# Attention scores of a hybrid decoder layer: zero-padded 128-row keys against 64-row keys

## What was changed

The keys are no longer padded. `kT` has two tiles, one for each branch, as they come out of the transposes, and a score matmul takes the 64 rows that belong to its head: partitions 0 to 63 for even heads, 64 to 127 for odd ones. `kcg` has one tile instead of two. DVE's two clears go. On ACT four half-height copies of keys become two full-height ones, and two copies of compressed keys become one. The four heads of `cmp_scores` share one PSUM bank; they are now done in the order 0, 2, 1, 3, and TensorE waits in the middle for its own heads 0 and 2 (`cs_half`), so that upper-half and lower-half matmuls do not write that bank at once.

```diff
-        kz = at("kz", [P, 4, S])
+        kT = at("kT", [P, 2, S])
-        kcg = at("kcg", [P, 2, NCMP])
+        kcg = at("kcg", [P, NCMP])
...
+                    p0 = (r % 2) * 64
                     w = (t + 1) * P
-                    nc.tensor.matmul(ps[:, n % 3, 0:w], qT[:, r // 2, t * P:(t + 1) * P],
-                                     kz[:, 2 * b + r % 2, 0:w], start=True, stop=True).then_inc(s_psum, 1)
+                    nc.tensor.matmul(ps[:, n % 3, 0:w], qT[p0:p0 + 64, r // 2, t * P:(t + 1) * P],
+                                     kT[p0:p0 + 64, b, 0:w], start=True, stop=True).then_inc(s_psum, 1)
...
-                    for r in range(R):
+                    for r in (0, 2, 1, 3):
+                        if r == 1:
+
+                            ins.then_inc(cs_half, 1)
+                            pe.wait_ge(cs_half, 4 * g + (t + 1))
+                        p0 = (r % 2) * 64
                         ins = nc.tensor.matmul(ps[:, 7, r * NCMP:(r + 1) * NCMP],
-                                               qT[:, r // 2, t * P:(t + 1) * P],
-                                               kcg[:, r % 2, :], start=True, stop=True)
+                                               qT[p0:p0 + 64, r // 2, t * P:(t + 1) * P],
+                                               kcg[p0:p0 + 64, :], start=True, stop=True)
...
-                act.wait_ge(kz_zeroed, 1)
-                for a in range(2):
-                    half = slice(a * 64, (a + 1) * 64)
-                    A(kcg[half, a, :], kcT[half, bass.ds(g * NCMP, NCMP)], ACT.Copy)
-                for n in range(2):
+                A(kcg[:, :], kcT[:, bass.ds(g * NCMP, NCMP)], ACT.Copy)
+                for n in range(4):
                     act.wait_ge(n_tr, 4 * g + n + 1)
-                    A(qT[:, n, :], ps[:, n, :], ACT.Copy).then_inc(n_trs, 1)
-                for b in range(2):
-                    act.wait_ge(n_tr, 4 * g + b + 3)
-                    for a in range(2):
-                        half = slice(a * 64, (a + 1) * 64)
-                        ins = A(kz[half, 2 * b + a, :], ps[half, 3 + b, :], ACT.Copy)
-                    ins.then_inc(n_trs, 1)
+                    dst = qT[:, n, :] if n < 2 else kT[:, n - 2, :]
+                    A(dst, ps[:, n if n < 2 else 1 + n, :], ACT.Copy).then_inc(n_trs, 1)
...
-            V.memset(kz[:, :, :], 0.0)
-            V.memset(kcg[:, :, :], 0.0).then_inc(kz_zeroed, 1)
```

More of the change, by code:

```diff
@@ L219, in layer_kernel @@
             "gate_done", "gate_saved", "up_saved", "h_hi", "h_lo", "y_done", "y_added"))
-        stored, kz_zeroed = sem("stored"), sem("kz_zeroed")
+        stored, cs_half = sem("stored"), sem("cs_half")
         block = ctx.enter_context(nc.Block())
```

## What the kernel has to compute

```python
q = rms_norm(heads(nsa_q, 16), q_gain) * 64 ** -0.5
s_c = einsum('bqgrd,bngd->bgrqn', qb, k_cmp)     # compressed branch, 31 keys
p_c = masked_softmax(s_c - slopes * dist_c, dist_c >= 0)
o_c = einsum('bgrqn,bngd->bqgrd', p_c, v_cmp)
s_s = einsum('bqgrd,bqgnld->bgrqnl', qb, gk)     # selected branch: all 8 blocks at 512 tokens
s_w = einsum('bqgrd,bkgd->bgrqk', qb, kwb)       # window branch, 512 tokens
o = gate0 * o_c + gate1 * o_s + gate2 * o_w
```

## Baseline

| What | Value |
|---|---|
| median of 3 runs | 2766.02 us (2763.07 to 2767.0) |
| the profiled execution: time | 2766.02 us |
| the profiled execution: span | 2764.2 us |
| PE busy | 2541.9 us (92%) |
| PE weight loads | 2070.3 us (75%) |
| DVE, ACT, POOL busy | 1060.8, 850.5, 1057.2 us (38%, 31%, 38%) |
| the chain that ended last | PE 89%, DVE 6%, ACT 2%, DMA 2% |

### Its profile

How to read it: one execution, slowest core, us unless ns; L and a number is a source line. 1 busy time by engine, 2 the same in 40 slices (tenths; PEclk the granted TensorE clock), 3 DMA queues, 4 the chain that set the end, 5 groups by cost and what they waited for, 6 DMA issues and landing times.

```text
span 2764.2 us, 35964 instructions
## 1 busy us (share of the span) xinstructions
PE 2541.9 (92%) x11497; PEld 2070.3 (75%) x11497; DVE 1060.8 (38%) x1626; ACT 850.5 (31%) x1571; POOL 1057.2 (38%) x816
## 2 busy tenths in 40 slices
PE   5699999956479999997999999999999999999998
PEld 4677778845367777876888888888888888888887
DVE  4756777767334552113131222222222313131404
ACT  3032222221255653323323222222222222222222
POOL 0034445521300002442444444444444444444444
PEclk9999999975778999998999999999999999999999
DMA  9837777720200003221222222222222222222233
GB/s 335 271 134 259 272 273 274 269 103 0 78 1 1 0 0 114 91 91 51 94 92 94 96 91 91 98 91 91 99 91 91 94 95 91 94 96 91 91 99 121
DMA packets 86615, 318.57 MB, mean 115 GB/s; under 512 B 9632, under 2 KB 10288, under 8 KB 85040
## 3 DMA queue, kind: packets, MB, share of 16 engines
q1 hardware_dynamic: 84672, 306.44, 32.5%
q10 hardware_dynamic: 1904, 11.62, 1.1%
HBM read 313.82 MB, written 4.19 MB: 115 GB/s over the span
## 4 chain that ended last, share of the span: by engine, by line
PE 89%; DVE 6%; ACT 2%; DMA 2%; issue 1%; ACTq 0%; DVEq 0%; SPq 0%
PE ps L347 75%; PE ps L597 3%; PE ps L626 3%; PE ps L615 1%; PE ps L478 1%; DMA modw<-in_mstream 1%; DVE macc L987 1%; PE ps L557 1%; DVE macc L989 1%; PE ps L604 1%; PE ps L410 1%; PE ps L401 1%; DMA xin<-in_x 0%; PE ps L394 0%; DVE dtmp L1281 0%
## 5 line engine op out<-in xcount | busy, mean ns | idle before, releaser
L289 POOL TENSOR_TENSOR wlo<-raw,whi 128x512 fp32r<-128x512 f32 x744 | 1004.0, 1350 | 1400.5 <-ACT whi L706 1400.5
L706 ACT ACTIVATE whi<-raw 128x512 fp32r<-128x512 f32 x744 | 469.7, 632 | 1493.8 <-PE ps L347 1488.9
L347 PE MATMUL ps<-hfH,whi 128*128 128x512 f32 x1408 | 559.4, 397 | 5.0 <-DVE hfull L1291 5.0
L347 PE MATMUL ps<-hfL,whi 128*128 128x512 f32 x1408 | 559.1, 397 | 0.0
L347 PE MATMUL ps<-hfH,wlo 128*128 128x512 f32 x1408 | 559.0, 397 | 0.0
L1307 DVE TENSOR_TENSOR hfull<-gsil,ps 128x512 f32<-128x512 f32 x44 | 30.3, 688 | 893.2 <-PE ps L347 449.9
L347 PEld LDWEIGHTS ps<-hfH,whi 128*128 128x128 f32 x1408 | 265.9, 189 | 70.2 <-DVE hfull L1291 5.4
L347 PEld LDWEIGHTS ps<-hfL,whi 128*128 128x128 f32 x1408 | 265.9, 189 | 64.7
L347 PEld LDWEIGHTS ps<-hfH,wlo 128*128 128x128 f32 x1408 | 265.8, 189 | 64.9
L347 PE MATMUL ps<-wlo,huH 128*128 128x512 f32 x704 | 280.8, 399 | 0.0
L347 PE MATMUL ps<-whi,huL 128*128 128x512 f32 x704 | 277.5, 394 | 0.0
(11 more groups left out here) (243 smaller groups left out, 2704.3 us busy)
## 6 DMA issues: line engine op xcount, KB each, us to landing
raw<-in_wstream SPq DMA_DIRECT2D x372, 512.0 KB, 3.3
modw<-in_mstream SPq DMA_DIRECT2D x192, 512.0 KB, 4.9
xin<-in_x SPq DMA_DIRECT2D x4, 1024.0 KB, 8.3
w1s<-in_w ACTq DMA_DIRECT2D x2, 2048.0 KB, 7.8
x<-in_x ACTq DMA_DIRECT2D x4, 1024.0 KB, 8.7
out_y<-x SPq DMA_DIRECT2D x16, 256.0 KB, 3.2
grow<-in_grow_bias SPq DMA_DIRECT2D x1, 2048.0 KB, 18.5
cmpb<-in_cmp_tab ACTq DMA_DIRECT2D x1, 1024.0 KB, 9.7
```

Of the source, the lines that this page charges most:

```text
L289: nc.gpsimd.tensor_tensor(wlo[:, s, :], raw[:, r, :], whi[:, s, :].bitcast(F32), ALU.subtract).then_inc(unit_ready, 1)
L347: ins = nc.tensor.matmul(acc, lhs, rhs, start=first and n == 0, stop=last and n == 2)
L706: A(whi[:, k % SPLIT, :], raw[:, k % 8, :], ACT.Copy).then_inc(unit_hi, 1)
```

## On the chip

Run time went up by 6.7%.

The changed kernel takes 2949.65 us (2949.36 to 2949.95, 4 runs) against 2765.28 us before in the same comparison: 1.067 times the time, with an interval of 1.0658 to 1.0683. That is +184.4 us; +194 had been forecast. The profiled execution has a span of 2949.0 us, 184.8 more than before.

A forecast was written before the change was run, and what follows sets the result against it. TensorE was taken to bound the attention. Clock +167, changes of height +33, compressed scores 0 and heads -5.7 gave +194 us, so 2960 us, with a range from 2785 to 2995.

The forecast's parts named there:

- the signs of the clock: Attention: clock near 0.5 in all groups, four-chunk values 1.5 to 1.7 us, attention some 190 us longer.
- The clock, the term that decides: Attention: half-height scores and stalls keep TensorE from the high clock except moments at the heads; +167 us; low-clock case 0.68.
- the 1.95: Attention units: ratio of time per chunk at low to high clock, 1.07 against 0.55 us.
- the 176: Attention: of 194 us at the high clock, the 176 us that follow the clock and become 1.95 times as long.
- after seven of the eight: L478's half-height bursts, before the attention: clock stayed at 0.50 after seven of eight, taken as half-height work counting less.
- The 11 us that the full-height stage took: Group 1 of the attention before: high clock came 11 us after the first scores, so the stage barely earns it.
- the first rival: Attention: clock as today, only changes of height cost, 2788 us; 2846 if it rises late; 0.20 for both.
- The changes of height: Around score blocks in the attention: 0.30 us a block at the low clock, 110 blocks, 33 us, between 0 and 72.
- The compressed scores with `cs_half`: `cmp_scores`, 16 times: overlap of halves against the wait in the middle, -0.4 to +0.5 us each, taken as 0.
- The heads: Group heads: fewer key copies gain 0.96 us a group, dropped clears 1.87 in group 0; 5.7 us gained.
- The second: Attention: changes of height free and half-height work counts in full for the clock; 2760 us; chance 0.10.
- The late rise with stalls: Attention, within the first rival: stalls delay the clock's rise until the third token tile; +58 us more, 2846 us.

The follow-up runs named there:

- the burst of halves in turn: Kernel before plus extra bursts ahead of the attention; in this one half-height matmuls alternate lower and upper half; high clock after 3.1 us; run 2943.65 us with all bursts.
- full-height bursts: Kernel before plus bursts ahead of the attention, here 24 full-height matmuls of 512 columns after idle time; high clock after 3.5 us; run 3005.39 us with all bursts.
- the half-height burst: Same run as the full-height burst (3005.39 us): 24 half-height matmuls of 512 columns, all in the same half; 41.2 us busy, never at the high clock.
- the tiny half-height matmuls: Kernel before, full-height scores kept, with a one-column matmul on 64 rows added ahead of each score block; 2905.28 us, ratio 1.0507.
- the control: Kernel before with a full-height one-column matmul added ahead of each score block, so no change of height; 2800.54 us, ratio 1.0128.
- fastest kernel of this study: Kernel before with keys' copies split between ACT and DVE, clears moved later, and unread full-height matmuls filling TensorE's waits at the heads; 2746.87 us, ratio 0.9935.

## Looking back

### Why the prediction was right

The direction, the low clock as the cause and the time, 10 us off, came out as forecast. So did the signs of the clock that were named ahead: 0.50 but for two moments, values of a four-chunk unit at 1.60 us, the attention 188 us longer. Three terms of the sum missed, partly against each other, so that 194 is nearer to 184.8 than its terms deserve.

**The clock, the term that decides.** Forecast: low through the attention, but for moments at the heads; +167 us. It is low, at 0.50 for 221.8 us in a row. The size was a little off: the span grew by 184.8, the stalls account for 110 blocks x 0.38 = 42, the heads for -6.6 and the compressed scores for -6 to -9 (below), which leaves 155 to 159 for the clock. In the trace before, the seven stretches at 1.00 last 194.4 us together, as forecast, and TensorE is busy in 178.9 of them, so the 18 us of waits were right too. The four-chunk unit bears out the 1.95. At that ratio 155 to 159 us are what 163 to 167 of the 176 would give; where the other 9 to 13 went stays open. Part of it is seen: TensorE's waits for the exponentials (L615, after: L621) fell from 6.4 to 3.0 us.

**Its evidence was weaker than told.** The prediction leaned on "after seven of the eight" bursts of L478 the clock stayed at 0.50. In the kernel after, whose L478 is the same, four of the eight are followed by 1.00, one of them in the row 625.10:628.50 above. And L478 changes between the lower and the upper half after every four matmuls, so it comes nearer to the burst of halves in turn, which brings the clock, than to lone halves. That these bursts pointed the right way was luck; the conclusion was right for another reason, that halves which stand alone do not bring the clock. The 11 us that the full-height stage took was the better sign.

**Clock rule and measurement.** The Trainium skill (TensorE: Matmul & The Clock Gate, Part 1: The HAM clock gate) lets the clock follow how busy the engine was. It stands beside the first rival, 2788 to 2846 us. The full-height bursts agree, with 1.00 after 3.5 us; the half-height burst, 41.2 us busy at 0.50, does not. The measurement decides: in these bursts the rows in use count as well.

**The changes of height.** Forecast 0.30 us a block, as 0.10 in and 0.20 out; measured 0.19 and 0.19, 0.38 in sum, so 42 us in place of 33, within the range of 0 to 72. The step that failed is that the values' weight loads cover most of the load into half height, which was to leave 0.10: it is 0.19, as much as the way out. That every change pays is what "Mode switching requires drain" says in the Trainium skill (TensorEngine Tiling (Array Packing), Tiling Modes, Key Properties), and the chain agrees, 0.62 against 0.43; for the columns of L347 it does not.

**The rest.** The compressed scores with `cs_half` were put at 0, between -0.4 and +0.5 us each. They gain: 1.55 - 1.18 = 0.37 us each in the chain, 5.9 us, and 9.3 by the run that leaves this part out, outside the 6.4 that the range allowed. The step that failed is that the wait in the middle eats up what the halves side by side give back. The gain was seen at the low clock only: in the kernel before, whose clock is mostly high, this part alone costs 25 us, and the clock rises later there and drops out. The heads: 0.96 us for each group was forecast and 5.32 - 4.36 = 0.96 measured; group 0's transposes start 790.98 - 788.22 = 2.76 us earlier, 1.87 forecast. Of the rest, 0.59 us is no part of the change: ACT's last copies of the stage before start at 787.08 in place of 787.67. Together 6.6 in place of 5.7. The durations of half-height matmuls are those of full height (0.86 us each in the burst), as forecast.

**The rivals.** The second, free changes and full credit, falls with both measurements. The late rise with stalls (2846 us) is what the tiny half-height matmuls show alone: it was to cost 9 + 19 + 58 = 86 us with the stalls, and there, with a clock that rises 53 to 80 us after the heads, it is 105 over the control (90 in the execution traced).

### What to carry to other kernels

Padding a contraction of 64 rows with zeros to 128 can be the faster form: the padded matmul takes no longer, and it brought TensorE the high clock here, which a stream of lone half-height ones did not. If half height is wanted for its memory or its copies, issue lower and upper halves as neighbours. And a few unread full-height matmuls in the waits at the head of a loop gained 17 us here; the fastest kernel of this study is 2746.87 us.

### What the runs showed of the hardware

From the low clock, half-height matmuls did not reach the high one in 41.2 us; from the high one they kept it for 19.7 us; mixed with full-height values and transposes they lost it 10 us after the head. Half the columns brought the high clock after 5 us, and turns of 128 and 64 columns had it for 31.2 us. A change of height costs 0.29 us at the low clock between 512-column matmuls, and 0.19 in the attention. Upper and lower halves of 512 columns overlap almost fully, 12.4 / 58 = 0.21 us for each instruction against 19.7 / 46 = 0.43 at the high clock. Two orders of the same half-height work, one of them in steps of 256 columns, differ by 181 us.
